# A mixed transformer stack on one core: four raw and eight split weight chunks, with splits, transposes and first matmuls moved between stages

**Trace summary.** How to read it: one execution, slowest core, us unless ns; L and a number is a source line. 1 busy time by engine, 2 the same in 40 slices (tenths; PEclk the granted TensorE clock), 3 DMA queues, 4 the chain that set the end, 5 groups by cost and what they waited for, 6 DMA issues and landing times.

```text
span 1711.7 us, 26975 instructions
## 1 busy us (share of the span) xinstructions
PE 1643.7 (96%) x9586; PEld 1384.6 (81%) x9586; DVE 1132.8 (66%) x1928; ACT 932.7 (54%) x1590; POOL 218.3 (13%) x260
## 2 busy tenths in 40 slices
PE   7997999999999988999998999998999999899998
PEld 6777988887888876888887788887688888688887
DVE  5666554556777769776567665667866565976564
ACT  5463455644555477654446654448754446765443
POOL 3024520100000008110003000003100000700000
PEclk9998999999999999999999999999999999999999
DMA  8540056546556462566664366643366665246662
GB/s 278 142 136 23 3 162 183 172 136 208 165 172 194 145 196 82 160 187 191 187 186 151 105 184 187 194 148 126 103 206 188 191 195 155 76 150 192 187 195 74
DMA packets 159538, 270.30 MB, mean 158 GB/s; under 512 B 15244, under 2 KB 44379, under 8 KB 159451
## 3 DMA queue, kind: packets, MB, share of 16 engines
q1 hardware_dynamic: 157931, 263.35, 49.9%
q0 software_dynamic: 1504, 5.79, 1.0%
q10 hardware_dynamic: 16, 0.00, 0.0%
HBM read 268.04 MB, written 1.07 MB: 157 GB/s over the span
## 4 chain that ended last, share of the span: by engine, by line
PE 84%; DVE 6%; ACT 5%; POOL 3%; issue 2%; DMA 0%; DVEq 0%; SPq 0%; ACTq 0%; POOLq 0%
PE p_AC L2694 13%; PE p_AC L2696 12%; PE p_AC L2698 12%; PE p_UP L2729 6%; PE p_TP L2729 6%; PE p_UP L2694 5%; PE p_UP L2696 5%; PE p_UP L2698 5%; PE p_TP L2780 4%; PE p_TP L2731 3%; PE p_UP L2731 3%; ACT t_wh L1460 1%; DVE t_wl L2149 1%; PE p_AC L2717 1%; PE p_AC L2715 1%
## 5 line engine op out<-in xcount | busy, mean ns | idle before, releaser
L2149 DVE TENSOR_TENSOR t_wl<-t_raw,t_wh 128x1024 fp32r<-128x1024 f32 (+3 forms) x519 | 605.5, 1173 | 442.1 <-ACT t_wh L1460 439.0
L1460 ACT ACTIVATE t_wh<-t_raw 128x1024 fp32r<-128x1024 f32 (+2 forms) x525 | 528.8, 1015 | 535.5 <-PE p_AC L2698 261.2
L2694 PE MATMUL p_AC<-t_wh,t_uTh 128*128 128x512 f32 (+1 forms) x612 | 190.2, 392 | 3.9 <-DVE t_uTl L2361 1.7
L2696 PE MATMUL p_AC<-t_wl,t_uTh 128*128 128x512 f32 (+1 forms) x612 | 188.9, 390 | 0.0
L2698 PE MATMUL p_AC<-t_wh,t_uTl 128*128 128x512 f32 (+1 forms) x612 | 188.8, 390 | 0.0
L2694 PE MATMUL p_UP<-t_wh,t_hT 128*128 128x512 f32 (+1 forms) x464 | 146.2, 396 | 4.5 <-DVE t_hT L2197 3.3
L2696 PE MATMUL p_UP<-t_wl,t_hT 128*128 128x512 f32 (+1 forms) x464 | 143.5, 391 | 0.0
L2698 PE MATMUL p_UP<-t_wh,t_hT 128*128 128x512 f32 (+1 forms) x464 | 142.8, 389 | 0.0
L2729 PE MATMUL p_UP<-t_hT,t_wh 128*128 128x512 f32 x448 | 141.0, 396 | 0.0
L2729 PE MATMUL p_TP<-t_hT,t_wh 128*128 128x512 f32 x448 | 139.4, 392 | 0.0
L2696 PEld LDWEIGHTS p_AC<-t_wl,t_uTh 128*128 128x128 f32 x612 | 115.1, 188 | 24.4
(11 more groups left out here) (373 smaller groups left out, 2624.7 us busy)
## 6 DMA issues: line engine op xcount, KB each, us to landing
t_raw<-in_w_up SPq DMA_DIRECT2D x128, 512.0 KB, 4.1
t_raw<-in_w_down SPq DMA_DIRECT2D x128, 512.0 KB, 3.9
t_raw<-in_w_in SPq DMA_DIRECT2D x72, 512.0 KB, 3.7
t_raw<-in_w_up SPq DMA_DIRECT2D x88, 256.0 KB, 4.1
t_raw<-in_a_w_in SPq DMA_DIRECT2D x24, 512.0 KB, 3.9
t_raw<-in_w_down SPq DMA_DIRECT2D x44, 256.0 KB, 3.2
t_raw<-in_a_w_out SPq DMA_DIRECT2D x16, 512.0 KB, 3.3
t_raw<-in_b_w_in SPq DMA_DIRECT2D x12, 512.0 KB, 3.8
```

The costliest lines, as they stand in the source:

```text
L1460: A_(wh[:, c % SPL, 0:size(c)], raw[:, c % RAW, 0:size(c)], ACT.Copy).then_inc(high_done, 1)
L2149: V.tensor_tensor(wl[:, c % SPL, 0:n], raw[:, c % RAW, 0:n], wh[:, c % SPL, 0:n].bitcast(F32), ALU.subtract).then_inc(split_done, 1)
L2694: M(outs[t], a_hi[t], w_hi[:, k, :], start=first and k == 0, stop=False)
L2696: M(outs[t], a_hi[t], w_lo[:, k, :], start=False, stop=False)
```

**Starting point.**

| what | value |
|---|---|
| median of three runs | 1,714.45 us |
| the profiled execution | 1,713.7 us, span 1,711.7 us, mean granted clock 0.993 |
| PE busy | 1,643.7 us (96%), 9,586 matmuls |
| DVE busy | 1,132.8 us (66%) |
| ACT busy | 932.7 us (54%) |
| POOL busy | 218.3 us (13%) |
| chain that ended last | PE 84%, DVE 6%, ACT 5%, POOL 3%, issue 2% |
| DMA | 270.30 MB, mean 158 GB/s |

**Reference program.**

```python
# first block
proj = rmsnorm(x, norm_mix) @ w_in
y_fox = fox_attention(fq, fk, fv, log_sigmoid(ff + bias))          # 8 heads of 128
qkv = silu(causal_dwconv(concat([gq, gk, gv]), gdn_conv_w))        # 4 taps
o = gated_delta_rule(l2norm(cq), l2norm(ck), cv, g, beta)          # 8 heads of 128
y_gdn = rmsnorm(o, gdn_norm) * silu(gz)
h = x + (sigmoid(gate_fox) * (y_fox @ w_branch_fox)
         + sigmoid(gate_gdn) * (y_gdn @ w_branch_gdn)) @ w_out
u_gate, u_val = split(causal_dwconv(rmsnorm(h, norm_ffn) @ w_up, ffn_conv_w))  # 2 x 2816
h = rmsnorm(h + (silu(u_gate) * u_val) @ w_down, norm_final)
# four layers: 0 and 3 index, 1 window, 2 latent
for i in range(4):
    y = (dsa_mixer, swa_mixer, mla_mixer)[i % 3](rms_norm(h, norm_mix[i]))
    h = h + y
    h = h + square(relu(rms_norm(h, norm_mlp[i]) @ w_up[i])) @ w_down[i]       # 4096 wide
```

**Change tried.** The raw ring shrinks from eight to four buffers and the split ring grows from four to eight. The first query block's eight K-tiles move into the delta rule as `dense(0)` to `dense(7)`, and its norm rows move into the block ahead of it; the next block's splits move between the inverse levels, and two subtractions of a level become one. Index layers split more query weights ahead of the index scores, do one K-tile of the query block before the index transposes, and put the query transposes before the last K-tile; one of GpSimd's three rests moves behind its powers. The window layer's value block moves into its attention core. The latent layer's key and query splits move ahead of its evacuations. The feed-forward and other parts have small moves of the same kind, not shown. The pool for software-made DMA descriptors is set to 4,096.

```diff
-RAW, SPL = 8, 4
+RAW, SPL = 4, 8
...
+        def norm_rows_pe(pe, n):
+
+            upto(pe, "nr_done", n // 2 + 1)
+            if n == 1:
+                upto(pe, "nr_in", 4)
+            if n >= 2:
+                upto(pe, "nn_done", n - 1)
+            for i in range(4):
+                col = 4 * n + i
+                last = pe.transpose(acc(2 + n % 2)[:, i * P:(i + 1) * P], nr[:, col:col + 1].broadcast_to([P, P]),
+                                    ident[:, :])
+            last.then_inc(sem("rb_done"), 1)
...
-            evacuated(pe, blk_gv[0])
+            dense(0)
+            dense(1)
+            evacuated(pe, blk_gv[1])
+            gate_sums_pe(pe, M)
             decay(0)
-            upto(pe, "gc_done", 1)
-            upto(pe, "nr_in", 4)
+            key_products(0)
+            key_products(1)
             decay(1)
-            evacuated(pe, blk_gv[1])
-            upto(pe, "nr_done", 4)
-            norm_rows(0)
-            norm_rows(1)
+            dense(2)
             decay(2)
-            norm_rows(2)
+            first_transposes(0)
+            dense(3)
+            key_products(2)
             decay(3)
-            for n in range(3, 8):
-                norm_rows(n)
-            upto(pe, "nn_done", 8)
-            upto(pe, "de_done", 8)
-            for g in range(4):
-                for i in range(4):
-                    t, h = uh(4 * g + i)
-                    last = M(acc(g, P, i * P), tk_(ck, h, t), tk_(ck, h, t), start=True, stop=True)
-                last.then_inc(sem("kk_done"), 1)
-            for g in range(2):
-                transposes([(up(g)[:, i * P:(i + 1) * P], tk_(ck, 4 * g + i, 0)) for i in range(4)], sem("kt_done"))
-            for g0 in (0, 2):
-                for g in (g0, g0 + 1):
-                    upto(pe, "aa_done", g + 1)
-                    for i in range(4):
-                        t, h = uh(4 * g + i)
-                        last = M(acc(g, P, i * P), tk_(ck, h, t), tk_(cq, h, t), start=True, stop=True)
-                    last.then_inc(sem("qk_done"), 1)
-                for g in (g0, g0 + 1):
-                    upto(pe, "b_done", g + 1)
-                    if g < 2:
-                        upto(pe, "kc_done", g + 1)
-                    else:
-                        pe.wait_ge(fm_done, 5)
-                    transposes([((up if g < 2 else tpb)(g % 2)[:, i * P:(i + 1) * P], first_b(g)[:, i * P:(i + 1) * P])
-                                for i in range(4)], sem("bt_done"))
+            first_transposes(1)
+            dense(4)
+            key_products(3)
+            dense(5)
+            first_transposes(2)
+            dense(6)
+            dense(7)
+            first_transposes(3)
...
+            def first_query_block(k):
+
+                _, c0, _, g = items[blk_fqk[0]]
+                if k == 0:
+                    pe.wait_ge(blk_free(g), g // 2)
+                use(c0 + k // 2, None, [bank(g, t) for t in range(NT)], hTh, hTl, k - k % 2, k == 0, k == KD - 1,
+                    range(k % 2, k % 2 + 1))
 
             block_mm(blk_gv[1], within=inside_gv1)
-            delta_rule_pe(pe, M, transposes, feature_transpose)
-            upto(pe, "o1_done", 2)
-            for m in range(6, 10):            upto(pe, "o1_done", 2)
-            for m in range(6, 10):
+            delta_rule_pe(pe, M, transposes, feature_transpose, first_query_block)
...
+                    c = {(3, 1): 0, (3, 3): 1, (4, 3): 2, (5, 1): 3}.get((level, g))
+                    if c is not None:
+                        next_high(c)
...
+                        pair = both_inverses[:, :, 4 * W * g:4 * W * (g + 1)]
+                        last = V.tensor_tensor(pair, pair, both_parts(g), ALU.subtract)
...
+                    c = {(4, 1): 0, (4, 3): 1, (5, 1): 2, (6, 1): 3}.get((level, g))
+                    if c is not None:
+                        next_low(c)
...
-                rests(q0, 0, 2)
+                rests(q0, 0, 3)
                 evacuated(dve, b["kv"])
                 kid = slot(1, 256, 1280).rearrange("p (t d e) -> p t d e", t=NT, d=2)
                 for t in range(NT):
@@ -953,14 +974,14 @@
                 upto(dve, "kit_ps", 2 * lb + 2)
                 upto(dve, "bias_half", lb + 1)
                 V.tensor_copy(slot(3, S, S), acc(2, S)).then_inc(sem("kc_ps"), 1)
-                rests(q0, 2, 3)
+                rests(q0, 3, 4)
+                rests(q1, 0, 1)
                 for h in range(4):
                     index_sum(h)
-                rests(q0, 3, 4)
+                rests(q1, 1, 2)
                 for h in range(4, 8):
                     index_sum(h)
                 key_copies()
-                rests(q1, 0, 1)
...
                 half_leaves_dve(dve, V, layer, 0, 1)
-                rests(out0, 0, 1)
...
-                        for c in range(q1_last - 2, q1_last + 1):
-                            pool_rest(c)
+                        pool_rest(q1_last - 1)
+                        pool_rest(q1_last)
                         norm_power(1, 0, 8)
                         norm_power(1, 8, 16)
+                        pool_rest(q1_last + 1)
...
                 def inside_q0(i):
                     if i == 0:
-                        upto(pe, "kid_done", lb + 1)
-                        transposes([(acc(2, P, t * P), dup[:, (NT + t) * P:(NT + t + 1) * P]) for t in range(NT)],
-                                   sem("kit_ps"))
...
+                begin_block(q0, 0)
                 transposes([(TP[:, k * S + t * P:k * S + (t + 1) * P], qi[:, t * COLS + k * P:t * COLS + (k + 1) * P])
                             for k in range(4) for t in range(NT)], sem("kit_ps"))
+                upto(pe, "kid_done", lb + 1)
+                transposes([(acc(2, P, t * P), dup[:, (NT + t) * P:(NT + t + 1) * P]) for t in range(NT)],
+                           sem("kit_ps"))
                 block_mm(q0, within=inside_q0)
-                block_mm(q1, within=inside_q1)
-                query_transposes_pe(pe, transposes, layer, 0)
+                block_mm(q1, within=inside_q1, ahead_of_last=lambda: query_transposes_pe(pe, transposes, layer, 0))
...
+                    if ahead_of_last is not None and i == len(cs_) - 1:
+                        use(c0 + i, None, [bank(g, t, w) for t in range(NT)], lh, ll, k0, False, True, left[:-1])
+                        ahead_of_last()
+                        left = left[-1:]
...
+                def value_chunk(k):
+                    _, c0, cs_, g = items[layer_blocks[n]["v"]]
+                    if k == 0:
+                        pe.wait_ge(blk_free(g), g // 2)
+                    use(c0 + k, None, [bank(g, t, 256) for t in range(NT)], hTh, hTl, 4 * k, k == 0, k == 1)
+
                 scores(0)
+                if n % 3 == 1:
+                    value_chunk(0)
                 for i in range(PAIRS + 3):
                     if i + 1 < PAIRS:
                         scores(i + 1)
-                    if n % 3 == 1 and i == HALF1_STEP[1]:
+                    if n % 3 == 1 and i == 0:
+                        value_chunk(1)
...
-            ahead(kv[0])
-            highs(kv[1], 0, 1)
-            highs(kv[2], 0, 1)
+            for j in range(3):
+                highs(kv[j], 0, 1)
+            high_half(stage_of[b["lat"]], 1)
+            sum_squares(stage_of[b["lat"]])
+            highs(kv[3], 0, 1)
+            highs(q[0], 0, 1)
+            highs(q[1], 0, 1)
...
-    nc = bacc.Bacc("TRN2", target_bir_lowering=False, num_devices=1)
+    nc = bacc.Bacc("TRN2", target_bir_lowering=False, num_devices=1, dynamic_dma_scratch_size=4096)
```

More of the change, by code:

```diff
@@ L389, in tk @@
         def tk(m):
-            home = slot(3, 1024) if m == 5 else slot(6, 1024, (m % 2) * 1024)
+            parked = pts_t[:, :, :].rearrange("p b n -> p (b n)")[:, 0:1024]
+            home = parked if m == 6 else slot(3, 1024) if m == 5 else slot(6, 1024, (m % 2) * 1024)
             return home.rearrange("p (t n) -> p t n", t=NT)
@@ L493, in build, with straight_part, turned_part, both_parts @@
         TTc = slot(TI, 1024, 1024).rearrange("p (u s) -> p u s", s=W)
+        both_inverses = slot(TI).rearrange("p (a n) -> p a n", a=2)
         units = lambda g: slice(4 * g, 4 * g + 4)
-        def quarter(bank):
-            return bank[:, 0:4 * W].rearrange("p (u s) -> p u s", s=W)
+        def straight_part(g):
+            return acc(2 * (g % 2), 4 * W).rearrange("p (u s) -> p u s", s=W)
+        def turned_part(g):
+            return acc(2 * (g % 2) + 1, 4 * W).rearrange("p (u s) -> p u s", s=W)
+        def both_parts(g):
+            return AC[:, 2 * (g % 2) * COLS:2 * (g % 2 + 1) * COLS].rearrange("p (a n) -> p a n", a=2)[:, :, 0:4 * W]
         UTs = hid[:, :].rearrange("p (b n) -> p b n", b=2)
@@ L684, in feature_quarter, with latent_act, latent_high @@
             return slot(slots[j // 2], 1024, (j % 2) * 1024)[0:QK3, :]
-        def latent_act(act, A_, b, read_block, ahead, highs):
```

(172 more changed lines are left out.)

148 lines of the change are left out of this document (74 added, 74 removed).

**Effect.** Change in run time: +1.5%.

The changed kernel takes 1,738.88 us (median of four runs, 1,735.96 to 1,741.22) against 1,714.05 us for the kernel before on the same chip: a ratio of 1.0147, 95% interval 1.0128 to 1.0166. It is 25 us slower. The profiled execution has a span of 1,738.0 us (before 1,711.7).

A forecast was written before the change was run, and what follows sets the result against it. TensorE was taken to bound the kernel, busy 1,643.7 of 1,711.7 us. Savings of 8 (delta rule), 5 (index), 2 (window) and 2.5 (latent) sum to 17.5 us, taking 1,714.5 to 1,697 us; range 1,684 to 1,710.

The forecast's parts named there:

- Four raw buffers should do: Weight loads: four raw buffers suffice, as VectorE and ScalarE are under two thirds busy in dense stretches; no cost counted.
- The adverse case: Four-slot raw ring, every stage change: six landings of about 4 us exposed, 1,721 us; slower by over 0.2% given 0.07.
- 5 us off the two index layers: Index layers: one of three GpSimd weight rests (2.41 us) moves behind the query norms, saving 2.5 us a layer.
- 8 us in the delta rule: 129 to 172 us: 10.4 us of first-query-block matmuls fill TensorE's waits; 8 of 14 us counted, VectorE's inverse chain remaining.
- 2 us in the window layer: Window layer, 4.7 us idle: value matmuls, about 5 us of filler, move between its first scores, saving 2 us.
- 2 to 3 us in the latent layer: Latent layer, where TensorE idles 6.5 us: splits made ahead return 2 to 3 us, entered in the sum as 2.5.

**Why the prediction was wrong.**

The main cause: with four raw buffers instead of eight, the first feed-forward went from 199.1 to 232.3 us, 33.2 us, more than the 17.9 us that the change gained elsewhere. Giving that loop's down chunks four buffers of their own, with the order of work left as changed, brought the changed kernel from 1,738.9 to 1,706.4 us and the stretch to 198.8 us. The new ring sizes alone, with the waits and the descriptor pool that go with them, brought the old kernel from 1,713.5 to 1,742.6 us and the stretch to 230.7 us.

**"Four raw buffers should do, since VectorE and ScalarE are busy under two thirds in dense stretches and now run eight chunks ahead": the step that failed.** A busy share says that an engine has time, not that its program lets it use it. ScalarE and VectorE work in program order, and in this loop the down chunks' split stands behind silu, product and its rounded copy. So the four down chunks, once landed, keep all four raw buffers until then, whatever room the split ring has. Only after that are the next four up chunks issued; the convolution stands behind their split in VectorE's order, and the product behind the convolution. The chain that ended last shows this ring with no TensorE in it, 20.7 us for a round that took 17.2 us before, when the chain held TensorE alone. The split ring's eight buffers could not stand in for raw ones: the order of the program forbids the early split. The other three feed-forwards, split in another order, kept their 181.8 to 182.1 us.

**The adverse case, in which the four raw buffers let weight loads fall behind at every stage change and the kernel takes 1,721 us: right part, wrong place and size.** It looked for the loss at six stage changes, about 4 us each. The loss came in a loop of eleven rounds, some 3 us a round.

**5 us off the two index layers: wrong in sign.** They grew by 6.4 and 4.6 us. Two moves did it. The query transposes need the top-k's leaf; put ahead of the last K-tile of the second query block, they make that K-tile wait for the top-k as well (TensorE waited 3.9 us a layer), and ScalarE, which squares that block before it copies the transposes, is late for the scores (3.6 us in layer 0). With the transposes alone put back, the layers took 98.1 and 96.4 us instead of 102.2 and 101.1. Second, the earlier splits of the query weights let GpSimd start its rests beside VectorE's index sums, where before they ran beside the top-k. Before, GpSimd waited for a rest of VectorE's own that stood behind the key copies; now that rest stands ahead of the sums, and GpSimd waits for ScalarE's copy only (GpSimd's timeline in layer 0, before and after):

```profile
649.10 7.69 POOL L2080 TENSOR_TENSOR t_wl<-t_raw,t_wh 128x1024 fp32r<-128x1024 f32 x3 [10.40 <-DVE t_wl L2149]
```

```profile
664.35 5.51 POOL L2137 TENSOR_TENSOR t_wl<-t_raw,t_wh 128x1024 fp32r<-128x1024 f32 x2 [7.78 <-ACT t_wh L1508]
```

Pairs of sums took 2.7 us instead of 0.75 us, and the top-k began later. Holding GpSimd back until the sums were done restored the sums, slowed the key copies instead, and gave only 1.4 and 0.4 us. TensorE's mean granted clock over the two layers also fell, from 1.00 and 0.96 to 0.97 and 0.93; how much of the growth is the clock's, no run separates. Held until the key copies were done too, with the down chunks' own buffers and the transposes put back, the layers came to 95.4 and 94.5 us, 192.3 us before and 189.9 us now in sum, a gain of 2.4 us where 5 us was forecast. The prediction had priced what left the chain of waits (a rest of 2.4 us) and not what the moved work would run beside.

The Trainium skill, on its page "SBUF — State Buffer", section "Who interferes with whom", says that a VectorE instruction with two inputs in SBUF contends with a GpSimd instruction that reads SBUF. By that rule the sums, which read a head's scores and the running sum, had to slow down wherever the rests were put beside them. The trace agrees: 0.75 us alone, 2.7 us beside.

**8 us in the delta rule: right, with a gain beside it that was not counted.** From 129 to 172 us TensorE's idle time fell from 9.4 to 2.0 us and its granted clock rose from 0.88 to 1.00. One wait of 3.4 us, which the prediction put down to VectorE's inverse update, was on VectorE's attention products; the change moved these behind the first inverse level, and the wait is gone. The whole stretch up to the first feed-forward fell by 13.2 us. The new ring sizes alone took 5.3 us off it with 129 to 172 us hardly changed (9.1 us idle, clock 0.88), so that part was not gained there; the other 7.9 us came with the order.

**2 us in the window layer, 2 to 3 us in the latent layer: nearly right.** They fell by 2.9 and 1.8 us.

With the three faults mended the kernel takes 1,694.2 us, near the forecast 1,697 us. That it is so near is partly luck: 13.4 us came off up to the first feed-forward, where 8 us were forecast, and 2.4 us off the index layers, where 5 us were. Most of the gains were seen where they are; what was missed is what the same change took elsewhere.

**What to carry to other kernels.**

When a buffer ring is made smaller, follow one buffer round the loop: who frees it, what stands ahead of that in the freeing engine's program, and what waits for the next load. If that ring of waits, landing times included, is longer than the round of the bounding engine, the loop slows in every round, however idle the engines are. And when work is moved earlier, look at what it now runs beside and at what stands behind it in each engine's order, not only at the wait that it leaves.

**What the runs showed of the hardware.**

VectorE's index sums and key copies slow nearly to the length of GpSimd's rests when they run side by side: the index sum pairs took 2.7 us instead of 0.75 us, a single sum up to 2.32 us, beside two GpSimd rests that took 5.51 us together; key copies took 2.64 us a pair instead of 0.48 us, beside two that took 5.20 us. The top-k's maximum did not slow: 0.62 us a pair beside the rests in the kernel before (649.46 us) and 0.62 us without them.

Issuing is part of such a ring too: the eight DMA issues of four up chunks took 4.48 us on SyncE's queue, 0.37 us each on the chain with gaps between.
